# FFN weight chunks asked for on ScalarE's queue, mixer weights on the sync queue

**Profile.** One profiled execution on the slowest core, in us unless ns is written; L12 is line 12 of the kernel. 1 busy time (PEld: TensorE's weight loads), 2 busy tenths in 40 slices (PEclk: granted clock), 3 DMA queues, 4 the chain that ended last, 5 costly groups with the idle time before them and its releaser, 6 DMA issues.

```text
span 2505.0 us, 41806 instructions; the slowest of 8 cores (2494.3 to 2505.0 us)
## 1 busy us (share of the span) xinstructions
PE 2433.0 (97%) x13314; PEld 1162.9 (46%) x13314; DVE 1389.4 (55%) x2535; ACT 927.3 (37%) x1649; POOL 206.3 (8%) x292
## 2 busy tenths in 40 slices
PE   4999999999999999999999999999999999999998
PEld 2444444444444444444444444444444444444444
DVE  5753466444385485386386386486486476434243
ACT  2311311222444444444444444444444434222221
POOL 1001100000100100101100100100101001000000
PEclk9999999999999999999999999999999999999999
DMA  9999799859498789789698656656665755865653
GB/s 264 234 253 241 231 214 251 229 190 306 158 239 218 235 232 217 227 227 238 211 220 244 210 194 213 209 200 200 226 197 187 235 162 179 286 206 189 220 192 122
DMA packets 136306, 545.20 MB, mean 218 GB/s; under 512 B 16416, under 2 KB 18720, under 8 KB 123552
## 3 DMA queue, kind: packets, MB, share of 16 engines
q1 hardware_dynamic: 120688, 440.20, 54.7%
q0 software_dynamic: 6192, 43.00, 12.8%
q10 hardware_dynamic: 9216, 59.33, 7.6%
HBM read 516.78 MB, written 94.37 MB: 244 GB/s over the span
## 4 chain that ended last, share of the span: by engine, by line
PE 88%; DMA 7%; DVE 2%; issue 1%; SPq 1%; ACT 0%; DVEq 0%; POOL 0%; ACTq 0%; POOLq 0%
PE psum_all L558 23%; PE psum_all L574 22%; PE psum_all L598 21%; PE psum_all L627 4%; DMA fw<-wf_s 4%; PE psum_all L620 4%; PE psum_all L724 4%; PE psum_all L636 2%; PE psum_all L504 1%; DMA stg<-w_cond 1%; PE psum_all L638 1%; DMA fw<-w_ffn 1%; DMA mw<-wm_s 1%; PE psum_all L612 1%; PE psum_all L659 1%
## 5 line engine op out<-in xcount | busy, mean ns | idle before, releaser
L598 PE MATMUL psum_all<-fw,act 128*128 128x512 bf16 x2288 | 536.8, 382 | 24.3 <-DMA fw<-wf_s 16.0
L558 PE MATMUL psum_all<-hF,fw 128*128 128x512 bf16 x2288 | 543.1, 380 | 3.6 <-DMA fw<-wf_s 3.1
L574 PE MATMUL psum_all<-hF,fw 128*128 128x512 bf16 x2288 | 541.7, 380 | 0.0
L906 ACT ACTIVATE tg<-psum_all 128x512 f32<-128x512 f32 x352 | 210.0, 597 | 700.5 <-PE psum_all L558 685.1
L1174 DVE SCALAR_TENSOR_TENSOR tg<-tg,psum_all 128x512 f32<-128x512 f32 x352 | 240.8, 684 | 282.0 <-ACT tg L906 279.3
L598 PEld LDWEIGHTS psum_all<-fw,act 128*128 128x128 bf16 x2288 | 219.8, 98 | 288.9 <-issue 47.0
L558 PEld LDWEIGHTS psum_all<-hF,fw 128*128 128x128 bf16 x2288 | 218.6, 98 | 258.6 <-issue 13.2
L574 PEld LDWEIGHTS psum_all<-hF,fw 128*128 128x128 bf16 x2288 | 218.2, 98 | 254.2 <-issue 7.8
L1180 DVE SCALAR_TENSOR_TENSOR act<-tg,psum_all 128x512 bf16<-128x512 f32 x352 | 241.1, 685 | 76.2 <-PE psum_all L574 70.1
L1191 DVE TENSOR_TENSOR ob<-psum_all,G 128x512 f32<-128x512 f32 x112 | 74.8, 687 | 144.1 <-ACT tg L913 143.4
L913 ACT ACTIVATE tg<-psum_all 128x512 f32<-128x512 f32 x128 | 75.9, 599 | 180.7 <-PE psum_all L598 163.9
(11 more groups left out here) (162 smaller groups left out, 2391.1 us busy)
## 6 DMA issues: line engine op xcount, KB each, us to landing
fw<-wf_s SPq DMA_DIRECT2D x320, 512.0 KB, 7.1
mw<-wm_s ACTq DMA_DIRECT2D x53, 1024.0 KB, 8.4
fwe<-wf_s SPq DMA_DIRECT2D x96, 512.0 KB, 4.4
stg<-w_cond SPq DMA_DIRECT2D x36, 1024.0 KB, 16.4
xre<-x SPq DMA_DIRECT2D x40, 512.0 KB, 13.5
wf_s<-w_ffn POOLq DMA_DIRECT2D x17, 1024.0 KB, 16.1
fw<-w_ffn POOLq DMA_DIRECT2D x32, 512.0 KB, 14.9
wf_s<-fw SPq DMA_DIRECT2D x32, 512.0 KB, 19.4
```

The source lines that it names most:

```text
L558: mt = P.matmul(bank(b), lhsT=w3[:, kk, 0:128], rhs=h[:, kk, :], start=(kk == 0), stop=(kk == 7))
L574: mt = P.matmul(bank(b + 1), lhsT=w3[:, kk, 128:256], rhs=h[:, kk, :], start=(kk == 0), stop=(kk == 7))
L598: mt = P.matmul(bank(tt), lhsT=acts[i][:, f, tt * 128:(tt + 1) * 128], rhs=wt[:, (f - f0) * 512:(f - f0 + 1) * 512], start=(f == 0), stop= ...
L906: A.activation(out=tg[(gi - 1) % 2][:], in_=bank(2 * (p % 2)), func=AF.Tanh, scale=0.5).then_inc(s_tanh, 1)
```

**Timings so far.**

- median of 3 runs: 2507.04 us (2504.5 to 2585.01)
- the profiled execution: 2506.0 us, its span 2505.0 us
- busy in the span: TensorE, VectorE, ScalarE: 2433.0 (97%), 1389.4 (55%), 927.3 us (37%)
- sync queue (q1): moved, share of 16 DMA engines: 440.20 MB, 54.7%
- ScalarE's queue (q10): 59.33 MB, 7.6%
- FFN chunks: requests, size, median us to landing: 320, 512.0 KB, 7.1 (five buffers)
- mixer weights on ScalarE's queue: 53, 1024.0 KB, 8.4

**Computes.**

```python
h = _rmsnorm(x, norm_pre[0]) * (1 + sc1) + sh1
y = _swiglu(h, ffn_w_in[0], ffn_w_out[0])        # 1024 -> 2 x 2816 -> 1024
x = x + 0.5 * gt1 * _rmsnorm(y, norm_post[0])
h = _rmsnorm(x, norm_pre[1]) * (1 + sc2) + sh2
y = _token_mixer(h, ...)   # one projection to q k v and to the recurrence's q f i g;
                           # sliding-window attention beside a gated linear recurrence; output projection
x = x + gt2 * _rmsnorm(y, norm_post[1])
h = _rmsnorm(x, norm_pre[2]) * (1 + sc3) + sh3
y = _swiglu(h, ffn_w_in[1], ffn_w_out[1])
x = x + 0.5 * gt3 * _rmsnorm(y, norm_post[2])
```

**Change tried.** From job 2 (the third) on, ScalarE waits for the release of a chunk's buffer and issues the load of the next chunk, ahead of the tanh of each gate step and ahead of each output step. The mixer weights go into SyncE's stream at the same or the next odd half step, in order with the loads and stores of tiles there. For job 0 and 1, and the first fill of the twelve buffers, all stays as it was.

```diff
+        def load_w(E, j, c):             # was inside sp(), with SP for E
+            t, land, _ = FW[j, c]
+            was = PREV[j, c]
+            if was is not None:
+                free, value = released(was[0], was[1])
+                E.wait_ge(free, value)
...
+            E.dma_start(out=t[:, 0:width(c)], in_=wf_s[JOBS[j][0], c, :, 0:width(c)]).then_inc(land, 16)

@@ actp(), per gate step and per output step
+            def next_weights(j, c):
+                was = (j, c) if c >= 0 else (j - 1, NCHUNK - 1)
+                if was in FOLLOWS:
+                    load_w(A, *FOLLOWS[was])
...
                 for p, (f, i) in enumerate(SEQ[j]):
+                    if j > 1:
+                        next_weights(j, p - 1)
                     if i == 0:
                         before(j, 2 * f)
                     gate_tanh(j, f, i, p)
...
                 for s, (n, i, ci) in enumerate(STEPS[j]):
+                    if j > 1 and not (j == LAST and n == 1):
+                        next_weights(j, NF + s - 1)
...
-                if mn and h in (36, 41, 56, 57):
-                    for name, used, value in {36: (("K", s_qk, 4 * mn),), 41: (("F", s_py, 4 * mn),), 56: (("V", s_yo, 4 * mn),), 57: (("G", s_yo, 4 * mn),)}[h]:
-                        load_mw(mn, name, used, value)
...
@@ sp()
+            def load_weights(m, mn, h):
+                if m is not None and h == 3:
+                    load_mixer(m, "O0", s_pg, 4 * m + 4)
+                if m is not None and h == 35:
+                    load_mixer(m, "O1", s_qk, 4 * m + 4)
+                if mn and h == 37:
+                    load_mixer(mn, "K", s_qk, 4 * mn)
+                if mn and h == 41:
+                    load_mixer(mn, "F", s_py, 4 * mn)
+                if mn and h == 57:
+                    load_mixer(mn, "V", s_yo, 4 * mn)
+                    load_mixer(mn, "G", s_yo, 4 * mn)
+                if mn is not None and h == 59:
+                    load_mixer(mn, "Q", s_pf, 4 * mn + 4)
+                if mn is not None and h == 65:
+                    load_mixer(mn, "Y", s_pv, 4 * mn + 4)
...
+                    load_weights(m, mn, 43 + 2 * k)      # output step k; then, as before:
                     if m is not None:
                         if k in (5, 6):
                             load_mres(m, k - 3)
                         if 5 <= k <= 8:
                             store_mres(4 * m + k - 5)
...
                     if (k in (6, 8) and j < LAST) or (j == LAST and k in (4, 5)):
                         load_res(j, {6: 0, 8: 1, 4: 0, 5: 1}[k])
```

More of the change, by code:

```diff
@@ L873, in pe @@
                         mod_matmuls(MOD_PE[j, "o", s], (X0, X1))
+        def load_w(E, j, c):
+            if (j, c) not in FW:
+                return
+            t, land, _ = FW[j, c]
[3 more added lines that the diff above has]
+                E.wait_ge(free, value)
+                if was[0] == 0:
+                    E.wait_ge(WB[was[1]][0], WB[was[1]][1])
+            else:
+                E.wait_ge(s_yo, 4 * NB)
+                E.wait_ge(s_k2t, 4 * NB)
+            if j == 1:
+                E.wait_ge(WB[c][0], WB[c][1])
+            if (j, c) == (6, 0):
+                E.wait_ge(d_wf1, 16 * 13)
+            if j == 6 and c >= 26 and c % 2 == 0:
+                E.wait_ge(d_wf2[(c - 26) // 2], 16)
+            E.dma_start(out=t[:, 0:width(c)], in_=wf_s[JOBS[j][0], c, :, 0:width(c)]).then_inc(land, 16)
         def actp():
@@ L1749, in store_mres @@
                 SP.dma_start(out=x2_d[T * 128:(T + 1) * 128, :], in_=om[T % 4]).then_inc(X2S[T][0], 16)
[L1751 to L1770, removed]
             def store_w(c):
@@ L1783, in load_mw, with load_mixer @@
                 SP.dma_start(out=t[:].rearrange("p k c -> p (k c)"), in_=wm_s[MG[name], :, 0:8 * MGW[name]]).then_inc(land, 16)
+            def load_mixer(m, name, used, value):
+                t, land, _ = MW[m, name]
+                if m == 0:
+                    SP.wait_ge(d_wm[name], 16)
+                SP.wait_ge(used, value)
+                SP.dma_start(out=t[:].rearrange("p k c -> p (k c)"), in_=wm_s[MG[name], :, 0:8 * MGW[name]]).then_inc(land, 16)
+            def load_weights(m, mn, h):
[14 more added lines that the diff above has]
+                    load_mixer(mn, "Y", s_pv, 4 * mn + 4)
             def load_mod(v, q):
@@ L1822, in sp @@
                         f_, i_ = SEQ[j][p - 1]
[L1823 to L1826, removed]
+                        if j < 2 and i_ == NBK[j] - 1 and (j, f_) in FOLLOWS and FOLLOWS[j, f_][0]:
+                            load_w(SP, *FOLLOWS[j, f_])
+                    elif j == 1 and (j - 1, NCHUNK - 1) in FOLLOWS:
+                        load_w(SP, *FOLLOWS[j - 1, NCHUNK - 1])
                     if i != NBK[j] - 1:
@@ L1848, in sp @@
                                 store_res(j - 1, k)
+                    load_weights(m, mn, 2 * f - 1)
                     if mn is not None and f in (1, 2, 5, 9):
@@ L1871, in sp @@
                         i_, was = NBK[j] - 1, (j, NF - 1)
-                    if i_ == NBK[j] - 1 and was in FOLLOWS and FOLLOWS[was][0] and not (j == LAST and n == 1):
-                        load_w(*FOLLOWS[was])
+                    if j < 2 and i_ == NBK[j] - 1 and was in FOLLOWS and FOLLOWS[was][0]:
+                        load_w(SP, *FOLLOWS[was])
                     if j == 0 and i == 0:
@@ L1894, in sp @@
                     if j == MIX_END - 1 and 6 <= k <= 11:
-                        load_w(MIX_END, 2 * k - 12)
-                        load_w(MIX_END, 2 * k - 11)
+                        load_w(SP, MIX_END, 2 * k - 12)
+                        load_w(SP, MIX_END, 2 * k - 11)
             for tt in range(4):
```

**Predicted.** The prediction took TensorE, busy 97% of the span, to bound the kernel. It summed 2507 - 15 (late FFN chunks) + 23 (waits for V) + 2 (ScalarE) = 2517 us, range 2495 to 2542.

**Effect.** Slower: a run takes 1.4% more time than it did.

| | before | after |
|---|---|---|
| median | 2507.23 us (10 runs) | 2540.25 us (9 runs, 2534.16 to 2559.3) |
| ratio | | 1.0144 (95% interval 1.012 to 1.0168) |
| profiled execution, spans of the 8 cores | 2494.3 to 2505.0 us | 2517.6 to 2544.0 us |
| mean of the 8 spans | 2500.7 us | 2529.2 us |
| mean granted TensorE clock, mean of the 8 cores | 0.996 | 0.992 |

What follows compares the result with a forecast made beforehand.

Steps and rivals of the forecast that it cites:

- TensorE bounds the kernel, and late FFN chunks are what the change can mend, 15 us: TensorE busy 97% of the span; of 19.1 us waits for FFN chunks late on the sync queue, 15 us saved.
- V goes out 4.1 us later and TensorE waits 3.3 us for it in each of seven jobs, 23 us: SyncE's stream: V's request behind a residual load, landing after 9.2 us; TensorE waits 3.3 us in seven jobs, 23 us.
- The clock is full and stays: TensorE's clock: full before the change and unchanged by it, with no term in the sum.
- On ScalarE each request costs 0.33 us and mostly hides, 2 us: ScalarE's stream: each chunk adds 0.33 us of issue, mostly hidden since ScalarE is 37% busy; 2 us allowed.
- The other mixer weights have slack: Mixer weights besides V: G, asked for next, is used much later and has slack, and so have the others.
- The way to a clearly slower kernel: V takes 13.1 us in the shared queue, seven 7.2 us waits, no chunk mended: 2562 us; over 2% slower: 0.11.

**Why the prediction was wrong in size: the cause was found, the loss came out over three times as large.**

The prediction was 2517 us, 10 us slower than before; measured were 2540 us, 33 us slower. Two terms of the sum failed, in the mean of the cores: the clock was put at nothing and fell, and 9.1 us of the longer span are no wait but slower matmuls, as far as the clock tells; and the cost on ScalarE was put at 2 us, where TensorE's waits for work of other engines grew by 11.8 us. The main cause was named beforehand: **in the sync stream the request for V, the mixer's 1 MB weight block, stands behind a residual load that waits for VectorE's third output tile, so V lands after TensorE is ready for it.** TensorE's waits for V rose from 1.6 to 21.3 us in the mean of the cores. With V asked for ahead of that residual load, and nothing else altered, the ratio to the kernel before fell from 1.0144 to 1.0027. With V and G alone put behind it in the kernel before, the ratio was 1.0242.

Point by point:

- *TensorE bounds the kernel, and late FFN chunks are what the change can mend, 15 us.* Right. Waits for them fell from 15.6 to 0.7 us in the mean of the cores, 14.9 us. The Trainium skill (DMA: Bandwidth & Descriptors, section "Issuing engines are not separate DMA queues") says that transfers started by ScalarE, SyncE or GpSimd interleave on the same 16 DMA engines. The trace fits: the chunks' median time to landing went from 7.1 to 5.7 us, but a store of a token tile on the sync queue, in flight beside them, took 26.1 us to land where it had taken 18.0. The two queues together moved the same 499.5 MB in 62.3% of the 16 engines' span before and 60.1% after.
- *V goes out 4.1 us later and TensorE waits 3.3 us for it in each of seven jobs, 23 us.* Right, and near in size: seven waits, 22.9 us on the traced core, 19.7 us more than before in the mean. In one hand-over there TensorE was ready 5.7 us after V's request, where 5.9 were forecast. They were uneven: on the traced core 6.2 and 5.5 us in the first two of the seven jobs, about 2 us in the last three.
- *The clock is full and stays.* Wrong: this term was put at nothing though the sum itself forecast seven new pauses. The cost of a pause need not end with the landing: after one of 5.5 us the granted clock was 0.50, and the next sixteen matmuls took 2.9 us more than at full clock; after one of 3.3 us, the size that was forecast, eight matmuls took 3.49 us in place of 1.89. The mean clock fell from 0.996 to 0.992, and 9.1 of the 28.5 us by which the mean span grew are no wait of TensorE. By an estimate from these two clocks, 0.004 of 2529 us is about 10 us, so the two agree. With V in time the profiled clock was 0.997 again.
- *On ScalarE each request costs 0.33 us and mostly hides, 2 us.* Wrong in size: TensorE's other waits, for work of ScalarE and VectorE, grew by 11.8 us. Three parts of it can be told apart. One pause in the third job is 4.8 us, and no request on ScalarE makes it: a store of a token tile landed 26.1 us after its request, GpSimd stood before it, VectorE, ScalarE and TensorE behind GpSimd, and TensorE waited 6.0 us on the traced core. The pause is missing with the FFN chunks back on the sync queue, where the store takes 18.8 to 21.2 us, and it stays without the casts (5.6 us). The second part, 5.3 us more of waits for three results of ScalarE and VectorE, goes with long requests: the median request took 0.33 us, but some held ScalarE for up to 6.5 us. Without the casts the longest took 1.7 us and these waits all but went; with V in time they fell to 1.3 us although requests of up to 6.2 us remained, so how much the long requests alone cost stays open. The third part is 1.9 us of short waits, seven or so on each core. With the FFN chunks alone on ScalarE's queue the other waits grew by 8 us and the chunks' fell by 13, and the kernel took 2504.4 and 2505.7 us against 2505.9: the slowest core gained nothing.
- *The other mixer weights have slack.* Nearly right: waits for them were 2.6 us in the mean, 4.7 us once on the traced core.

The sum with the measured terms: 19.7 + 2.6 - 14.9 + 11.8 + 0.2 (rounding and the start) + 9.1 = 28.5 us in the mean of the cores. The time counts the slowest core, whose extra over the mean grew too, hence 33 us in the medians. The way to a clearly slower kernel, a wait of 7.2 us for V each time, was most nearly met when V and G alone were moved: 34.7 us of waits in the mean of the cores, 5.0 for each, and 2.4%. Why V is later there than in the changed kernel stays open.

The mixer weights' half of the change alone took 2539.3 us, ratio 1.0139, which is all of the loss.

**What to carry to other kernels.**

Before a transfer is moved to another engine's stream, read which wait stands ahead of it there, and compare the new request time plus its landing time with the first use; here a lead of 10.0 us for a landing of 9.2 us left nothing, and moving one request ahead of one load was worth 29 us. Ask of each new pause of TensorE what the clock takes behind it: 2.9 us behind one of 5.5 us here, nothing behind one of 1.83 us. A request in the stream of an engine that computes can hold what stands behind it: one of 4.02 us made TensorE wait 3.10 us. And look at what the moved transfers now travel beside: the chunks landed sooner, a store on the other queue took 8 us longer to land, and a chain of four engines hung on that store.

**What the runs showed of the hardware that was not expected.**

- A pause of 3.10 us of TensorE was followed by eight matmuls that took 3.37 us in place of 1.89, and one of 5.49 us by sixteen matmuls in 6.67 us where 3.78 are usual, at a granted clock of 0.50. One of 1.83 us was followed by eight in the usual 1.89 us. The Trainium skill (TensorE: Matmul & The Clock Gate, Part 1) says that the gate has just these two levels and follows how busy the array has lately been; the windows agree, 1.00 before the pause and 0.50 behind it.
- A DMA request can hold its engine: 326 ns in the median of 302 on ScalarE, up to 6463 ns, and 1732 ns at most once GpSimd's casts were gone. On SyncE, in the kernel before, it was up to 6323 ns between 640 and 1400 us. What holds it the profile doesn't show.
- A store of 512 KB on the sync queue took 23.2 to 26.2 us to land on the eight cores with the chunks on ScalarE's queue, 18.0 to 20.3 us while the chunks shared its queue, and 18.8 to 21.2 us with the mixer weights alone moved to it. That is the case at one place of the kernel, the end of the third job.
